# Stick-breaking attention: the causal mask added by TensorE, three buffers for X, and V copied out of PSUM by VectorE

**Profile.** How to read it: one execution, slowest core, us unless ns; L and a number is a source line. 1 busy time by engine, 2 the same in 40 slices (tenths; PEclk the granted TensorE clock), 3 DMA queues, 4 the chain that set the end, 5 groups by cost and what they waited for, 6 DMA issues and landing times.

```text
span 3048.6 us, 44628 instructions; the slowest of 8 cores (3017.1 to 3048.6 us)
## 1 busy us (share of the span) xinstructions
PE 2403.9 (79%) x13384; PEld 969.5 (32%) x13616; DVE 1875.7 (62%) x3277; ACT 1662.8 (55%) x1885; POOL 339.3 (11%) x428
## 2 busy tenths in 40 slices
PE   4787878867777677767775556899998989899999
PEld 2343433333222222212221112443433434334444
DVE  5877767772899989999999998231313222222311
ACT  5575757652899989989997997211111111111110
POOL 2211111100000000000002000203121212112100
PEclk8899889878899999999996999999999999999999
DMA  7411111001000000000025002738293937374654
GB/s 210 108 36 36 46 35 46 20 13 25 1 1 1 11 1 1 1 12 1 1 36 117 1 1 49 118 63 165 72 158 80 148 84 131 95 120 98 110 103 84
DMA packets 66757, 185.86 MB, mean 61 GB/s; under 512 B 6112, under 2 KB 18400, under 8 KB 66528
## 3 DMA queue, kind: packets, MB, share of 16 engines
q0 software_dynamic: 39200, 110.64, 22.3%
q1 hardware_dynamic: 27328, 72.37, 7.5%
HBM read 268.44 MB, written 20.97 MB: 95 GB/s over the span
## 4 chain that ended last, share of the span: by engine, by line
PE 51%; ACT 19%; issue 12%; DVE 9%; DMA 7%; DVEq 0%; ACTq 0%; POOLq 0%; SPq 0%; POOL 0%
ACT E L688 11%; PE pz L588 10%; DMA ring<-wgu 5%; PE po L569 4%; PE pc L569 4%; PE po L574 4%; PE po L303 4%; PE pc L574 4%; PE pz L447 4%; PE pz L540 3%; PE po L477 3%; PE pz L338 2%; ACT L L694 2%; PE pz L413 1%; PE po L498 1%
## 5 line engine op out<-in xcount | busy, mean ns | idle before, releaser
L688 ACT ACTIVATE E<-pz 128x2048 bf16<-128x2048 f32 (+1 forms) x288 | 518.2, 1799 | 12.5 <-PE pz L447 7.0
L891 DVE TENSOR_TENSOR E<-E,X 128x1024 bf16<-128x1024 bf16 (+1 forms) x576 | 379.3, 659 | 0.2 <-ACT X L703 0.2
L703 ACT ACTIVATE X<-pc 128x1024 bf16<-128x1024 f32 (+1 forms) x288 | 286.2, 994 | 90.5 <-PE pc L463 45.1
L588 PE MATMUL pz<-Wd,actT 128*128 128x512 bf16 x1383 | 303.9, 379 | 2.4 <-DVE actT L994 1.1
L694 ACT ACTIVATE L<-L 128x1024 bf16<-128x1024 bf16 (+1 forms) x288 | 296.1, 1028 | 4.3 <-DVE L L922 3.9
L461 PE MATMUL pc<-L,sl 128*128 128x512 bf16 (+1 forms) x478 | 185.9, 389 | 119.9 <-ACT L L694 118.1
L646 ACT ACTIVATE expS<-pz 128x768 bf16<-128x768 f32 (+1 forms) x192 | 178.4, 929 | 179.6 <-PE pz L338 179.1
L899 DVE TENSOR_SCALAR E<-E 128x1024 bf16<-128x1024 bf16 (+1 forms) x576 | 213.4, 412 | 56.4 <-ACT E L688 49.1
L994 DVE TENSOR_TENSOR actT<-po,sg 128x512 bf16<-128x512 f32 x88 | 60.9, 692 | 297.5 <-PE po L574 297.5
L463 PE MATMUL pc<-L,tri 128*128 128x512 bf16 (+1 forms) x569 | 217.8, 393 | 19.8 <-ACT L L694 17.9
L1110 POOL DMA_DIRECT2D ring<-wgu x176 | 95.7, 544 | 1148.1 <-PE pc L574 583.0
(11 more groups left out here) (129 smaller groups left out, 3788.7 us busy)
## 6 DMA issues: line engine op xcount, KB each, us to landing
ring<-wgu POOLq DMA_DIRECT2D x176, 512.0 KB, 6.0
xs<-x SPq DMA_DIRECT2D x32, 512.0 KB, 5.8
cs<-rope SPq DMA_DIRECT2D x32, 512.0 KB, 4.0
xf<-x SPq DMA_DIRECT2D x32, 512.0 KB, 8.3
out<-xf SPq DMA_DIRECT2D x32, 512.0 KB, 2.6
Wp<-w_pairs POOLq DMA_DIRECT2D x8, 768.0 KB, 7.6
Wd<-w_down POOLq DMA_DIRECT2D x2, 2816.0 KB, 42.6
oA_d<-oAt POOLq DMA_DIRECT2D x32, 128.0 KB, 2.2
```

What stands on the lines that cost most here:

```text
L588: ins = e.matmul(banks[ny % 2], lhsT=actT[:, fc, blk(b4)], rhs=Wd[:, fc, ts(half)], start=(fc == 0), stop=(fc == NFC - 1))
L688: e.activation(out=E2[t % 5][:, :, :, q0:512], in_=pz[:, :, :, q0:512], func=AF.Exp).then_inc(a_E, 1)
L703: e.activation(out=X2[t % 2][:, :, q0:512], in_=pc[:, :, q0:512], func=AF.Exp, scale=-1.0).then_inc(a_X, 1)
L891: e.tensor_tensor(out=E, in0=E, in1=X2[t % 2][:, :, q0:512], op=ALU.mult).then_inc(d_A, 1)
```

**Old kernel.**

| what | before |
|---|---|
| time, median of 3 executions | 3057.61 us (3056.85 to 3077.73) |
| the profiled execution: its own time | 3050.2 us |
| the profiled execution: span of the slowest core (core 4) | 3048.6 us |
| busy TensorE / VectorE / ScalarE | 2403.9 / 1875.7 / 1662.8 us |
| stretch 1200 to 1500 us (inside stick-breaking): TensorE / VectorE / ScalarE busy | 211.03 / 277.81 / 275.13 of 300 us |
| mean granted TensorE clock in that stretch (share of full speed) | 0.95 |

**Task.**

```python
def _stick_breaking(q, k, v):
    """A[t,s] = beta[t,s] * prod_{s<j<t} (1 - beta[t,j]), beta = sigmoid(q.k/sqrt(d)), s < t."""
    ...
    def one_block(args):
        qblk, bidx = args
        z = jnp.einsum('bhqd,bhkd->bhqk', qblk, k, preferred_element_type=jnp.float32) * scale
        qpos = bidx * BLOCK + jnp.arange(BLOCK)
        causal = (kpos[None, :] < qpos[:, None])[None, None]
        log_beta = jax.nn.log_sigmoid(z)
        log_keep = jnp.where(causal, jax.nn.log_sigmoid(-z), 0.0)
        suffix = lax.cumsum(log_keep, axis=3, reverse=True) - log_keep
        a = jnp.where(causal, jnp.exp(log_beta + suffix), 0.0)
        return jnp.einsum('bhqk,bhkd->bhqd', a.astype(v.dtype), v, ...)
```

**Modification.** The multiply by a 0/1 mask on VectorE, on the diagonal steps, goes. In its place TensorE adds, in the PSUM accumulation of the scores, an identity matrix times a mask that holds 0 where a key is allowed and -1e30 where not, so that the exponential gives 0. X gets three buffers where it had two. The projected v of the next pair is copied out of PSUM by VectorE, as k was, and no longer by ScalarE; the waits' counts follow.

```diff
-    X2 = [sb(f"X2_{i}", [128, 2, 512], BF16, e_gb) for i in range(2)]
+    X2 = [sb(f"X2_{i}", [128, 2, 512], BF16, e_gb) for i in range(3)]
...
-                by = 0 if kind in "qv" else 1
+                by = 0 if kind == "q" else 1
...
-    by_pair = [(16 * pi, 12 * pi) for pi in range(4)]
+    by_pair = [(8 * pi, 20 * pi) for pi in range(4)]
+    unit_done = {(pi, kind, t): (by, k) for pi, kind, t, by, k in units}
...
@@ TensorE, z(t) @@
+            masked = J >= 2 * G
             for b in range(2):
                 for h in range(2):
                     hs = slice(h * 64, (h + 1) * 64)
                     ins = e.matmul(pz[:, b, h, q0:512], lhsT=qkv_of[pi][hs, 1, kb2(J, b)],
-                                   rhs=qkv_of[pi][hs, 0, G * 512 + q0:(G + 1) * 512], start=True, stop=True)
+                                   rhs=qkv_of[pi][hs, 0, G * 512 + q0:(G + 1) * 512], start=True, stop=not masked,
+                                   skip_group_check=True)
+            if masked:
+                for b in range(2):
+                    for h in range(2):
+                        ins = e.matmul(pz[:, b, h, q0:q0 + 256], lhsT=ident[:], rhs=sbm[:, b * 256:(b + 1) * 256],
+                                       start=False, stop=True, skip_group_check=True)
...
@@ TensorE, unit @@
             if kind == "T":
                 if half == 0:
-                    e.wait_ge(a_un, by_pair[pi - 1][0] + 4 * t + 4)
+                    e.wait_ge(d_un, unit_done[(pi, "v", 2 * t + 1)][1])
...
@@ ScalarE, X(t) @@
-            if t >= 2:
-                e.wait_ge(d_A, 2 * (t - 1))
-            e.activation(out=X2[t % 2][:, :, q0:512], in_=pc[:, :, q0:512], func=AF.Exp, scale=-1.0).then_inc(a_X, 1)
+            if t >= 3:
+                e.wait_ge(d_A, 2 * (t - 2))
+            e.activation(out=X2[t % 3][:, :, q0:512], in_=pc[:, :, q0:512], func=AF.Exp, scale=-1.0).then_inc(a_X, 1)
...
@@ VectorE, EG(t) @@
-            if J >= 2 * G:
-                e.wait_ge(d_c, 2 * t + 2)
-                ev = E[:, :, :, q0:q0 + 256]
-                e.tensor_tensor(out=ev, in0=ev, in1=sbm[:].rearrange("p (b q) -> p b q", b=2).unsqueeze(2)
-                                .to_broadcast([128, 2, 2, 256]), op=ALU.mult).then_inc(d_M, 1)
-                e.wait_ge(d_M, diag_upto[t + 1])
-            else:
-                e.wait_ge(d_c, 2 * t + 1)
+            e.wait_ge(d_c, 2 * t + 1)
...
@@ VectorE, unit @@
-                    e.tensor_copy(out=qkv_of[pi][:, 1, ts(t)], in_=po[:, 1, :]).then_inc(d_un, 1)
+                    e.tensor_copy(out=qkv_of[pi][:, "qkv".index(kind), ts(t)], in_=po[:, 1, :]).then_inc(d_un, 1)
...
@@ GpSimd, once at the start @@
-                keep(sbm[:, b * 256:(b + 1) * 256], [[1, 256]], -b, -2, ALU.is_gt)
+                keep(sbm[:, b * 256:(b + 1) * 256], [[1, 256]], -b, -2, ALU.is_gt, NEVER)
```

More of the change, by code:

```diff
@@ L20 @@
 NSTEP = 72
+NEVER = -1e30
 EMAX = 2.0 ** 31
@@ L210, in build @@
     p_v2 = sem("p_v2"); d_v2 = sem("d_v2"); p_un = sem("p_un"); a_un = sem("a_un"); d_un = sem("d_un")
-    p_z = sem("p_z"); a_E = sem("a_E"); d_M = sem("d_M"); d_c = sem("d_c"); d_F = sem("d_F"); d_B = sem("d_B"); d_G = sem("d_G"); a_sp = sem("a_sp"); p_C = sem("p_C")
+    p_z = sem("p_z"); a_E = sem("a_E"); d_c = sem("d_c"); d_F = sem("d_F"); d_B = sem("d_B"); d_G = sem("d_G"); a_sp = sem("a_sp"); p_C = sem("p_C")
     a_X = sem("a_X"); d_A = sem("d_A"); p_o = sem("p_o"); d_oB = sem("d_oB")
@@ L223, in build @@
     NS = len(steps)
-    diag_upto = [0]
-    for pi, G, J in steps:
-        diag_upto.append(diag_upto[-1] + (1 if J >= 2 * G else 0))
     run_of = [sum(1 for (_, _, J2) in steps[:i] if J2 == 0) for i in range(NS)]
@@ L890, in A @@
             e.wait_ge(a_X, t + 1)
-            e.tensor_tensor(out=E, in0=E, in1=X2[t % 2][:, :, q0:512], op=ALU.mult).then_inc(d_A, 1)
+            e.tensor_tensor(out=E, in0=E, in1=X2[t % 3][:, :, q0:512], op=ALU.mult).then_inc(d_A, 1)
         def EG(t):
@@ L1008, in pool_program, with keep @@
     def pool_program(e):
-        def keep(ap, pattern, base, cm, cmp):
+        def keep(ap, pattern, base, cm, cmp, fill=0.0):
             return e.affine_select(out=ap, in_=ap, pattern=pattern, base=base, channel_multiplier=cm,
-                                   compare_op=cmp, fill=0.0).then_inc(c_cut, 1)
+                                   compare_op=cmp, fill=fill).then_inc(c_cut, 1)
         e.dma_start(out=Wp[:], in_=wp_d[0].rearrange("(c p) e -> p c e", p=128)).then_inc(w_p, 16)
-        for tl in (ident, tri, sl, ones, dm1, sbm, bd):
+        for tl in (ident, tri, sl, ones, dm1, bd):
             e.memset(tl[:], 1.0).then_inc(c_set, 1)
+        e.memset(sbm[:], 0.0).then_inc(c_set, 1)
         e.wait_ge(c_set, 7)
```

**Forecast.** In the stick-breaking stage ScalarE was taken as nearly the pace-setter, VectorE almost as full. From 3057.6 us, 31 us of waits and 9 us of copies, 40 together, gave 3018 us, range 2988 to 3045.

**Effect.** New time over old: 0.987, so faster.

The changed kernel takes 0.987 of the time before (95% interval 0.9839 to 0.99), about 40 us less of 3057.

The account below looks back on a forecast made before the run.

Parts of the forecast that it names:

- The backlog at the diagonal: Stick-breaking stage: X's 41.0 us wait for VectorE's multiply comes from the mask multiply at diagonal steps; three quarters, 31 us, come back.
- The mask matmuls in the gap: TensorE, 64 diagonal steps: 256 small added matmuls lie in a gap of some 1.4 us between scores and Exp.
- The V copies: ScalarE loses 24 copies of about 0.61 us, 15 us; some 60%, 9 us, is gained, since VectorE is nearly as full.
- The 41.6 us for the cumulative matmuls stay.: Stick-breaking stage: ScalarE's idle time before X, waiting for the cumulative matmuls, 41.6 us, was expected to remain.
- The rival, 3091 us: VectorE waits return at L or E; V copies hold projection matmuls 24 x 1.4 = 33 us longer; slower given 0.05.

**Why the prediction was right, and where its sum was not.**

The main cause of the gain is that the mask multiply left VectorE's chain at the diagonal. The stick-breaking stage (from the first to the last start of E, the Exp of the scores) fell from 1123.6 to 1065.5 us with the whole change, 58 us less. With only the mask moved to TensorE it fell to 1079.1 us, 44 of these 58; on core 4 ScalarE's waits for VectorE shrank by 32.7 of the 47.6 us that its stage lost then. The time came out where it was forecast: 0.987 of before, about 40 us less, and the forecast of 3018 us was also 40 less. The direction and the mechanism were right. That the sum met the time so closely is luck, since two misses cancelled: the stage gained more than the sum, and the time fell by less than the stage.

**The backlog at the diagonal.** The prediction put ScalarE's wait of 41 us, the exponential X waiting for VectorE's multiply by X to free a buffer, down to VectorE falling behind through the mask, and expected three quarters back, 31 us. Over the whole stage of core 4, X's wait fell from 43.1 to 2.6 us, and the wait of the logarithm L for VectorE rose from 3.9 to 15.5; net 28.9 us. That term was right. So was the reading of the cause: with the mask alone moved, X's wait fell to 13.3 us, while a third buffer alone moved the 43 us from X to L and took 8 us off the stage.

**What it missed in that mechanism.** It counted the mask as 45 us of VectorE's work. When the mask went to TensorE and an equally long multiply stayed on VectorE, but behind the operation that feeds L, the stage still fell by 26.5 us; the work itself was worth the other 18. The multiply's place, with the hand-overs around it, cost more than its busy time.

**The mask matmuls in the gap.** Said to be free, and nearly so: there are four in each of 64 steps, and E waited for them in the first four steps of the stage alone, 11.1 us, against 7.0 us that it had waited for the scores before.

**The V copies.** For ScalarE's 24 copies of V, which go to VectorE, the prediction counted 9 us. That was too little. The V copy alone moved took 17.5 us off the stage: ScalarE was busy 10.7 us less, and X waited 14 us less for the cumulative matmuls.

**"The 41.6 us for the cumulative matmuls stay."** This is the step that failed. In the changed kernel that wait is 25.6 us, 16.7 less than the 42.3 of the whole stage before. With the V copy alone moved it is 28.2, because TensorE had stood at the next projection matmuls until ScalarE had copied V, with the cumulative matmuls behind them: its waits for ScalarE's copies fell from 33.7 to 14.6 us, and X's waits in the steps behind a V copy from 10.0 to 0.5 us (mean of the cores). The prediction had such a wait among its rows and used it for the rival alone. With the mask alone moved the wait falls to 29.9 as well, with the waits for copies nearly as before (28.3 us), and with the multiply kept on VectorE it is back at 38.2: VectorE's load acts on it too, directly or by the lower clock that comes with it (0.94 against 0.96); no run separates the two.

**The sum.** On core 4, ScalarE's account of the stage is: 17.7 us less busy time, 28.9 less waiting for VectorE, 16.7 less for the cumulative matmuls, and about 5 more for scores and for a free E buffer; 58 of the 60 us by which that stage became shorter. The forecast had 40 for the stage and took it for the whole time. The time fell by 40 because some 18 us of the stage's gain did not reach it. In the profiled execution 17 us were lost outside the stage, most of them on cores whose granted clock was lower there than before, but over all seven executions the mean of the cores' spans also fell by only 44 us. Why stays open. Had all 58 arrived, the time would have been 2999 us, still within the range of 2988 to 3045.

**The rival, 3091 us.** It held that the waits for VectorE come back at L or E, and that V copies in VectorE's queue hold TensorE's next projection matmuls longer. The first happened to 15.5 us of 43. The second did not: TensorE waited 0.3 us for VectorE's copies with the V copy alone moved, and not at all in the changed kernel.

**The parts together.** With the mask already on TensorE, the copy is worth 5 us of the stage, the buffer 0.6, both 13.6. The copy frees ScalarE by some 9 us, but puts VectorE behind again (X's wait for the multiply rises from 13.3 to 19.2 us). Why the buffer then gives 8.5 us is not shown by one wait: on core 4 it takes 2.4 us off ScalarE's busy time, 2.5 off its waits for VectorE and 3.8 off X's wait for the cumulative matmuls.

**What to carry to other kernels.**

A wait that names a buffer says where an engine stands, not what it lacks: before adding a buffer, look whether the engine that frees it is behind, because then the wait moves to the next instruction that needs that engine (43.1 us at X became 43.2 us at L). Take work first out of the middle of a chain, and give it to an engine with a gap at that very point: a multiply of that size cost 44 us of the stage in front of the operations that fed L, and 18 us behind them. When an engine waits for a copy, count what stands behind the wait in its program too: moving 24 copies of 0.6 us, 14.5 us of work, took 17.5 us off the stage, since cumulative matmuls that do not need the copy stood behind it. And the parts of a change do not add up: behind the mask the same copies were worth 5 us. Last, compare whole times as well as the stage: in whole time the change with all three parts was not seen to beat the mask alone (3000.5 to 3033.6 us against 3002.4 and 3002.6).

**What the runs showed of the hardware.**

The granted TensorE clock of the stage on core 4, 0.92 in the three kernels with the mask on VectorE, is 0.94 to 0.96 in the five with it on TensorE. In the kernel before it can be seen falling; windows of core 4 (us, busy time and instructions of PE, PEld, DVE, ACT and POOL, then clock, DMA share, GB/s), and TensorE's own timeline:

```profile
757.00:763.00 6.00, 3.51 (x21) 1.07 (x20) 4.84 (x12) 5.57 (x6) 0.00 (x0) 1.00 0.00 0
763.00:771.00 8.00, 5.80 (x25) 1.86 (x24) 7.54 (x16) 5.75 (x7) 0.00 (x0) 0.57 0.01 2
771.00:785.00 14.00, 9.00 (x52) 2.86 (x50) 12.32 (x27) 12.41 (x12) 0.00 (x0) 0.98 0.01 1
```

```profile
757.70 0.38 PE L463 MATMUL pc<-L,tri 128*128 128x512 bf16 x1
...
759.24 0.61 PE L447 MATMUL pz<-qkvX 64*128 64x512 bf16 x4 [0.84 <-ACT E L688]
...
762.44 0.61 PE L447 MATMUL pz<-qkvX 64*128 64x512 bf16 x4 [1.25 <-ACT E L688]
...
765.58 1.87 PE L498 MATMUL po<-hT,Wp 128*128 128x512 bf16 x4 [2.20 <-ACT qkvT L709]
...
767.46 0.63 PE L463 MATMUL pc<-L,tri 128*128 128x512 bf16 x1
...
771.51 0.38 PE L463 MATMUL pc<-L,tri 128*128 128x512 bf16 x1
```

TensorE stood 0.84 and 1.25 us for E, and then, from 763.4 us on, 2.20 us until ScalarE had copied a unit. The trace's record of the clock has the fall at 763.9 us, near the start of that last wait. The matmuls behind it run near the lower of the two levels, 1.2 GHz, and a cumulative matmul of 512 columns takes 0.63 us instead of 0.38.

The waits for copies do not by themselves set the stage's clock: moving V's copies alone took them from 33.7 to 14.6 us and left the clock at 0.92, while moving the mask alone left them at 28.3 us and the clock rose to 0.96. What in the moved mask raised it was not tested. How much of the fall in X's wait for the cumulative matmuls, 42.3 to 29.9 us with the mask alone moved, is the clock and how much the earlier start was not measured.
